# Fused two-layer trunk: the scaled norm shift of layer 0 added by GpSimd in place of two TensorE products per block, three buffers of down weights, MLP norms five places apart

### Which function is being tuned?

```python
# S = 4096 tokens, D = 1024, FFN_DIM = 2816, alpha = (2*DEPTH)**0.25
def pool_mixer(x, pool_w, layer_scale):        # windows 2, 4, 8, 16 over four channel groups
    for g, w in enumerate(POOL_WINDOWS):
        ...
        outs.append(mean - xf[..., sl])        # a constant added to x drops out here
    y = jnp.einsum('bsgc,gcd->bsgd', pooled, pool_w).reshape(B, S, D)
    return y * layer_scale

def conv_ffn(x, w_up, conv_w, conv_b, w_down):
    u = x @ w_up
    u = sum(up[:, j:j + S] * conv_w[j] for j in range(CONV_WIDTH)) + conv_b
    gate, val = jnp.split(u, 2, axis=-1)
    return (jax.nn.silu(gate) * val) @ w_down

for layer in range(DEPTH):
    y = hybrid_mixer(x, ...) if layer % 2 == 0 else pool_mixer(x, ...)
    x = layer_norm(alpha * x + y, ln_mix_g[layer], ln_mix_b[layer])
    y = conv_ffn(x, ...)
    x = layer_norm(alpha * x + y, ln_ffn_g[layer], ln_ffn_b[layer])
```

### Which lines change?

In layer 0 the product of ones and `brow` is gone from `pool2`, with the tiles and the setup that split alpha times the shift into three bf16 rows. Instead the shift is loaded in float32 to all partitions (`ab`), scaled by alpha on DVE in place 14, and added to each block on GpSimd right after the product with `ga`; only then is `ag` signalled, for which the additions of the linear map wait. Down weights go through three buffers where they had four. Block q of a tile starts its norm at place 36 + 5q where it was 37 + 4q (tile 14: 36 + 3q where it was 37 + 3q). In the mixer the attention values of a round wait for each PSUM bank on its own, and the first transposes wait for fewer of the constants that GpSimd builds.

```diff
--- before.py
+++ after.py
@@ -540,11 +540,11 @@
         e.wait_ge(s("PT"), u + 1)
         if n == 0:
             e.wait_ge(s("PTm"), i + 1)
-            if i:
-                e.wait_ge(s("onorm"), 2 * i)
             if i == 0:
                 e.wait_ge(s("const"), 17)
         for h in range(4):
+            if n == 0 and i and h % 2 == 0:
+                e.wait_ge(s("onorm"), 2 * i - 1 + h // 2)
             acc = ps[3 + h // 2][:, (h % 2) * 129:(h % 2) * 129 + 129]
 
             op = e.matmul(acc, M.PT[u % 6][:, h * 128:(h + 1) * 128], M.vck[:, kb, 0:129], start=n == 0 and h % 2 == 0, stop=n == i and h % 2 == 1)
@@ -580,7 +580,7 @@
         elif kind == "B":
             j, h = key[1], key[2]
             if j == 0:
-                e.wait_ge(s("const"), 17)
+                e.wait_ge(s("const"), 11)
             e.wait_ge(s("xs%d" % (j % 4)), 16 * (j // 4 + 1))
             for c in range(4):
                 op = e.transpose(b[:, c * 128:(c + 1) * 128], M.xs[j][:, (4 * h + c) * 128:(4 * h + c + 1) * 128], M.idf[:])
@@ -1110,14 +1110,14 @@
 NPAIR = 22
 NPL = NTL * NPAIR
 PA, PB = 14, 25
-LN0 = 37
-HR, WR, XR = 25, 4, 7
+LN0 = 36
+HR, WR, XR = 25, 3, 7
 LAST = NPL + 3
 END = NPL + 14
 
 
 def ln_place(T, q):
-    return LN0 + (3 * q if T == NTL - 2 else 4 * q)
+    return LN0 + (3 * q if T == NTL - 2 else 5 * q)
 
 
 def live(n):
@@ -1160,11 +1160,10 @@
     A.off = M.o_tab
     F.ga = A.alloc("ga", [128, D], F32)
     F.pw = A.alloc("pw", [128, 8, 256], BF16)
-    F.brow = A.alloc("brow", [128, D], BF16)
+    F.nb = [A.alloc("nb", [128, D], BF16)]
     F.Wc = A.alloc("Wc", [128, 4, 128], BF16)
     F.Wc0 = A.alloc("Wc0", [128, 4, 128], BF16)
     F.Wp = A.alloc("Wp", [128, 4, 16], BF16)
-    F.one = A.alloc("one", [128, 128], BF16)
     F.cw = A.alloc("cw", [128, 2, 44, 4], F32)
     F.halo = A.alloc("halo", [128, 22, 2, 2], F32)
     F.corr = A.alloc("corr", [128, 22, 2, 2], F32)
@@ -1198,17 +1197,13 @@
     F.xr = [A.alloc("xr", [128, D], F32) for _ in range(XR)]
     F.g1 = A.alloc("g1", [128, D], F32)
     F.b1 = A.alloc("b1", [128, D], F32)
-    F.nb = [A.alloc("nb", [128, D], BF16) for _ in range(2)]
+    F.ab = A.alloc("ab", [128, D], F32)
+    F.nb.append(A.alloc("nb", [128, D], BF16))
     F.pT = A.alloc("pT", [128, 8, 128], BF16)
 
-    A.off = M.o_xT0
-    F.beta = A.alloc("beta", [128, D], F32)
-    F.rest = A.alloc("rest", [128, D], F32)
-    assert A.off <= M.o_xT1
     A.off = M.o_qk[0]
     F.stg = A.alloc("stg", [128, 8, 256], F32)
     F.lsb = A.alloc("lsb", [128, D], F32)
-    F.hi = [A.alloc("hi", [128, D], BF16) for _ in range(2)]
     assert A.off <= M.o_qk[1]
     A.off = M.o_wq
     F.idf = A.alloc("idf", [128, 128], F32)
@@ -1235,8 +1230,7 @@
         wait_queries(e, s, M)
         e.wait_ge(s("pv"), G0(28))
         wait_full(e, s, M, ("K", 27, 1))
-        e.dma_start(out=F.beta[:], in_=io["ln_ffn_b0"].partition_broadcast(128)).then_inc(s("beta"), 16)
-        e.dma_start(out=F.ga[:], in_=io["ln_ffn_g0"].partition_broadcast(128)).then_inc(s("beta"), 16)
+        e.dma_start(out=F.ga[:], in_=io["ln_ffn_g0"].partition_broadcast(128)).then_inc(s("ga_in"), 16)
         e.dma_start(out=F.stg[:], in_=io["pool_w"].rearrange("g (cc p) d -> p (g cc) d", p=128)).then_inc(s("pw_in"), 16)
         e.dma_start(out=F.lsb[:], in_=io["lscale"].partition_broadcast(128)).then_inc(s("pw_in"), 16)
         e.dma_start(out=F.gcol[:], in_=io["gcol0"]).then_inc(s("pw_in"), 16)
@@ -1244,7 +1238,7 @@
             e.dma_start(out=F.cw[:, l, :, :], in_=io["cwb%d" % l]).then_inc(s("cw"), 16)
     if (i, p) == (30, 10):
         wait_full(e, s, M, ("O", NB - 1))
-        e.wait_ge(s("vset"), 12)
+        e.wait_ge(s("vset"), 9)
         for b in range(2):
             e.wait_ge(s("xb%d" % b), 32)
         sp_input(e, s, F, io, 0)
@@ -1266,9 +1260,7 @@
     if (i, p) == (28, 11):
         wait_queries(e, s, M)
         e.memset(F.corr[:], 0.0).then_inc(s("corr"), 2)
-        e.memset(F.brow[:], 0.0).then_inc(s("pm"), 1)
-        e.memset(F.mh[:], -0.5).then_inc(s("pm"), 1)
-        e.memset(F.one[:], 1.0).then_inc(s("pm"), 1)
+        e.memset(F.mh[:], -0.5).then_inc(s("pm"), 3)
         e.memset(F.idf[:], 1.0).then_inc(s("pm"), 1)
         e.iota(F.rci[:], pattern=[[1, 128]], base=1, channel_multiplier=0).then_inc(s("pm"), 1)
     if (i, p) == (28, 15):
@@ -1312,29 +1304,12 @@
 def dve_ffn_setup(e, s, F, i, p):
 
     if (i, p) == (28, 16):
-        e.wait_ge(s("beta"), 32)
+        e.wait_ge(s("ga_in"), 16)
         e.tensor_scalar(F.ga[:], F.ga[:], ALPHA, None, op0=ALU.mult).then_inc(s("vset"), 1)
-        e.tensor_scalar(F.beta[:], F.beta[:], ALPHA, None, op0=ALU.mult).then_inc(s("bsplit"), 1)
-    elif (i, p) == (28, 18):
-        e.wait_ge(s("bsplit"), 1)
-        e.tensor_copy(F.hi[0][:], F.beta[:]).then_inc(s("bsplit"), 1)
-        e.wait_ge(s("bsplit"), 2)
-        e.tensor_tensor(F.rest[:], F.beta[:], F.hi[0][:], op=ALU.subtract).then_inc(s("bsplit"), 1)
     elif (i, p) == (29, 4):
         for g in range(4):
             e.wait_ge(s("rcn_min"), g + 1)
             e.reciprocal(F.rcn[g][:], F.rcn[g][:]).then_inc(s("rcn_inv"), 1)
-    elif (i, p) == (29, 6):
-        e.wait_ge(s("bsplit"), 3)
-        e.tensor_copy(F.hi[1][:], F.rest[:]).then_inc(s("bsplit"), 1)
-        e.wait_ge(s("bsplit"), 4)
-        e.tensor_tensor(F.rest[:], F.rest[:], F.hi[1][:], op=ALU.subtract).then_inc(s("bsplit"), 1)
-    elif (i, p) == (29, 16):
-        e.wait_ge(s("bsplit"), 5)
-        e.wait_ge(s("pm"), 5)
-        e.tensor_copy(F.brow[0:1, :], F.hi[0][0:1, :]).then_inc(s("vset"), 1)
-        e.tensor_copy(F.brow[32:33, :], F.hi[1][32:33, :]).then_inc(s("vset"), 1)
-        e.tensor_copy(F.brow[64:65, :], F.rest[64:65, :]).then_inc(s("vset"), 1)
     elif (i, p) == (29, 18):
         e.wait_ge(s("pw_in"), 48)
         for j in range(8):
@@ -1421,13 +1396,12 @@
         if half == 0:
             e.wait_ge(s("pT"), 2 * B + 2)
             if B == 0:
-                e.wait_ge(s("vset"), 12)
+                e.wait_ge(s("vset"), 9)
         else:
             e.wait_ge(s("padd"), 2 * B + 1)
-        e.matmul(ps[3][:, :], F.one[:], F.brow[:, half * 512:(half + 1) * 512], start=True, stop=False)
         for g in (2 * half, 2 * half + 1):
             for cc in range(2):
-                op = e.matmul(ps[3][:, (g % 2) * 256:(g % 2 + 1) * 256], F.pT[:, 2 * g + cc, :], F.pw[:, 2 * g + cc, :], start=False, stop=g % 2 + cc == 2)
+                op = e.matmul(ps[3][:, (g % 2) * 256:(g % 2 + 1) * 256], F.pT[:, 2 * g + cc, :], F.pw[:, 2 * g + cc, :], start=cc == 0, stop=cc == 1)
         op.then_inc(s("p2"), 1)
 
     for n in range(END):
@@ -1514,8 +1488,6 @@
         for T, q, B in blocks_at(n, 1):
             if T < 8:
                 e.wait_ge(s("nm"), B + 1)
-                if B == 0:
-                    e.wait_ge(s("vset"), 12)
                 if B >= 2:
                     e.wait_ge(s("p1"), 2 * B)
                 e.activation(F.nb[B % 2][:], F.xr[B % XR][:], AF.Copy).then_inc(s("nb"), 1)
@@ -1611,6 +1583,9 @@
                 pool_add(B, 1)
         if n < NPL:
             taps(n, 0)
+        if n == 14:
+            e.wait_ge(s("ab_in"), 16)
+            e.tensor_scalar(F.ab[:], F.ab[:], ALPHA, None, op0=ALU.mult).then_inc(s("vset"), 1)
         half_pass(n, 0)
         for T, q, B in blocks_at(n, 0):
             stats(B, F.st[B % 4], "fbn", "res", 8 * T + 4 + q + 1, "nm")
@@ -1694,11 +1669,14 @@
             x = F.xr[B % XR]
             if T < 8:
                 e.wait_ge(s("nb"), B + 1)
-                e.wait_ge(s("vset"), 12)
+                e.wait_ge(s("vset"), 10)
+                e.tensor_tensor(x[:], x[:], F.ga[:], op=ALU.mult).then_inc(s("xg"), 1)
+                e.wait_ge(s("xg"), B + 1)
+                e.tensor_tensor(x[:], x[:], F.ab[:], op=ALU.add).then_inc(s("ag"), 1)
             else:
                 e.wait_ge(s("vec1"), 64)
                 e.wait_ge(s("nm"), B + 1)
-            e.tensor_tensor(x[:], x[:], F.ga[:], op=ALU.mult).then_inc(s("ag"), 1)
+                e.tensor_tensor(x[:], x[:], F.ga[:], op=ALU.mult).then_inc(s("ag"), 1)
         for T, q, B in blocks_at(n, 5):
             if T < 8:
                 x = F.xr[B % XR]
@@ -1788,6 +1766,7 @@
                 e.wait_ge(s("mr%d" % b), 32 * (NB // 2))
                 e.wait_ge(s("xb%d" % b), 16 * (NB // 2))
             sp_input(e, s, F, io, 1)
+            e.dma_start(out=F.ab[:], in_=io["ln_ffn_b0"].partition_broadcast(128)).then_inc(s("ab_in"), 16)
             e.dma_start(out=F.g1[:], in_=io["ln_mix_g1"].partition_broadcast(128)).then_inc(s("vec1"), 16)
             e.dma_start(out=F.b1[:], in_=io["ln_mix_b1"].partition_broadcast(128)).then_inc(s("vec1"), 16)
         for T, q, B in blocks_at(n, 7):
```

### What does the profiler show before the change?

The page is one execution under the profiler, slowest core; times in us unless marked ns, Lnnn a source line. Parts: engine busy times, 40 slices in busy tenths (PEclk is TensorE's granted clock), DMA queues, the critical chain, the costliest instruction groups (busy, mean ns, idle before and its releaser), DMA issues.

```text
span 2949.3 us, 54982 instructions; the slowest of 8 cores (2928.8 to 2949.3 us)
## 1 busy us (share of the span) xinstructions
PE 2797.2 (95%) x15672; PEld 1380.7 (47%) x15672; DVE 2039.0 (69%) x3428; ACT 1442.0 (49%) x2987; POOL 1178.1 (40%) x1442
## 2 busy tenths in 40 slices
PE   6899999999999999999999999999999999999997
PEld 3444555555655444444444444444444444444443
DVE  4556665555455867777777787777777777777776
ACT  3344555555656544454555444454444444444442
POOL 2344443333334323444445354444443433334334
PEclk9789999999999999999999999999999999999999
DMA  9528887674555532433334232554333233233232
GB/s 192 98 65 129 151 138 125 110 121 85 100 130 138 151 90 73 99 90 97 93 91 93 90 93 89 160 177 101 101 111 97 95 92 108 95 93 111 94 111 100
DMA packets 267667, 322.81 MB, mean 109 GB/s; under 512 B 106416, under 2 KB 227504, under 8 KB 265648
## 3 DMA queue, kind: packets, MB, share of 16 engines
q1 hardware_dynamic: 249712, 254.52, 29.5%
q0 software_dynamic: 17664, 64.77, 16.2%
HBM read 276.00 MB, written 109.05 MB: 131 GB/s over the span
## 4 chain that ended last, share of the span: by engine, by line
PE 82%; DVE 7%; issue 5%; ACT 2%; DMA 2%; POOL 1%; SPq 1%; DVEq 0%; ACTq 0%; POOLq 0%; another core or an unknown queue 0%
PE psb L1369 37%; PE psb L1386 17%; PE psb L579 5%; PE psb L550 4%; PE psb L665 4%; PE psb L569 4%; PE psb L535 3%; PE psb L536 3%; DVE u L1537 2%; DMA win<-w_in 1%; DVE u L1539 1%; PE psb L611 1%; DVE u L1545 1%; ACT xr L1481 1%; PE psb L1430 1%
## 5 line engine op out<-in xcount | busy, mean ns | idle before, releaser
L1369 PE MATMUL psb<-xT,wup 128*128 128x512 bf16 x5632 | 1328.0, 379 | 2.0 <-DVE u L1539 2.0
L1475 ACT ACTIVATE u<-psb,cw 128x512 f32<-128x512 f32 x704 | 545.7, 775 | 859.6 <-PE psb L1369 855.5
L1369 PEld LDWEIGHTS psb<-xT,wup 128*128 128x128 bf16 x5632 | 546.1, 98 | 639.2 <-issue 6.8
L1656 POOL TENSOR_TENSOR hT<-u 128x512 bf16<-128x512 f32 x352 | 447.8, 1272 | 933.3 <-ACT u L1503 933.0
L1537 DVE SCALAR_TENSOR_TENSOR u<-psb,cw,u 128x511 f32<-128x511 f32 x704 | 524.7, 745 | 331.0 <-ACT halo L1476 329.9
L1386 PE MATMUL psb<-wdn,hT 128*128 128x512 bf16 x2728 | 700.7, 380 | 14.9 <-DVE xr L1553 12.3
L1539 DVE SCALAR_TENSOR_TENSOR u<-psb,cw,u 128x510 f32<-128x510 f32 x704 | 526.8, 748 | 75.0 <-DVE u L1537 1.4
L1386 PEld LDWEIGHTS psb<-wdn,hT 128*128 128x128 bf16 x2728 | 266.0, 98 | 341.5 <-issue 24.3
L757 ACT ACTIVATE PT<-psb 128x512 bf16<-128x512 f32 x528 | 302.9, 596 | 241.7 <-PE psb L536 238.7
L1503 ACT ACTIVATE u<-u 128x512 f32<-128x512 f32 x352 | 221.2, 628 | 142.2 <-DVE u L1545 142.1
L550 PE MATMUL psb<-vck,PT 128*128 128x129 bf16 x2112 | 188.7, 221 | 21.8 <-DVE yO L898 12.6
(11 more groups left out here) (234 smaller groups left out, 2803.7 us busy)
## 6 DMA issues: line engine op xcount, KB each, us to landing
wdn<-wdn_bf SPq DMA_DIRECT2D x341, 256.0 KB, 2.8
xr<-x SPq DMA_DIRECT2D x96, 512.0 KB, 3.9
x<-xr SPq DMA_DIRECT2D x64, 512.0 KB, 3.1
wup_bf<-w_up POOLq DMA_DIRECT2D x16, 1408.0 KB, 17.5
wup<-wup_bf SPq DMA_DIRECT2D x20, 1024.0 KB, 10.4
out<-xr SPq DMA_DIRECT2D x32, 512.0 KB, 3.6
wdn_bf<-w_dn POOLq DMA_DIRECT2D x8, 1408.0 KB, 16.6
x1b<-xr POOLq DMA_DIRECT2D x32, 256.0 KB, 4.8
```

What stands on the lines that cost most here:

```text
L1369: op = e.matmul(ps[U % 3][:, :], F.wup[j // 4][:, half, c, c0:c0 + 128], F.xT[T % 2][:, c, :], start=c == 0, stop=c == 7)
L1475: e.activation(F.u[n % 3][:, half, :], ps[U % 3][:, :], AF.Identity, bias=F.cw[:, T // 8, jj, 3:4], scale=F.cw[:, T // 8, jj, 2:3]).then_i ...
L1656: e.tensor_tensor(F.hT[n % HR][:], F.u[n % 3][:, 0, :], F.u[n % 3][:, 1, :], op=ALU.mult).then_inc(s("hT"), 1)
```

### How fast was the old version?

| | before |
|---|---|
| times of 3 runs, us | 2949.61, 2967.51, 3314.46 (median 2967.51) |
| the profiled execution, us | 2950.89 (span of its slowest core 2949.3) |
| PE busy | 2797.2 us (95%) |
| DVE busy | 2039.0 us (69%) |
| ACT busy | 1442.0 us (49%) |
| POOL (GpSimd) busy | 1178.1 us (40%) |
| chain that ended last | PE 82%, DVE 7%, issue 5%, ACT 2%, DMA 2%, POOL 1% |
| granted TensorE clock by core | 0.983 to 0.993 |

### Did it help?

The kernel now needs 2.7% less time.

The changed kernel took 2878.66 us (median) where the kernel before took 2959.41 us on the same chip. One of the four runs of either kernel was disturbed (3314 and 3371 us, the cores of one die at a lower granted clock than the others); without it the ratio is 0.9732, 95% interval 0.9678 to 0.9787: 2.7% faster, some 79 us. The forecast was 2927 us in a range of 2900 to 2958 us.

The account below looks back on a forecast made before the run. TensorE, busy for 95% of the span, was taken to bound the kernel where the change acts. 15 + 14 + 4 - 3 = 30 us off 2951 to 2968 us gave about 2927 us, range 2900 to 2958 us.

Parts of the forecast that it names:

- Products of ones taken off TensorE: Layer-0 pooling: 64 products of 128x512 removed from PE, worth 15 us (24 at most), all on the path.
- Waits saved by the spacing: Layer-0 norm blocks five places apart: 14 us saved of PE's 36 us waiting for nb and pT over 32 blocks.
- The shift on GpSimd stays off the path: Layer-0 norm: 32 additions moved to GpSimd, 2.35 us each, 75 us of GpSimd time, expected off the path.
- Mixer waits: In the mixer, waiting for each PSUM bank alone saves about 4 us of PE's 12.6 us wait.
- The earlier first transposes save nothing: In the mixer, the earlier transposes save nothing, as the next block's load holds them.
- Three buffers of down weights: MLP down weights, landing in 2.8 us and asked for over two places ahead: 0 to 3 us lost.

### Why was the prediction right in its mechanism and wrong in its size?

The cause of the gain is the spacing of the norm blocks. Before, with blocks of 128 tokens starting four places apart (a tile of 512 tokens has 22 places), the second norm of one block met the first norm of the next on DVE, ACT and GpSimd; the steps that TensorE needs came late, and it waited. Five apart, with the first block at place 36, they don't meet. The kernel before with this spacing and nothing else took 2878.4 us where it took 2937.5 us: 59 us, against about 79 us for the whole change on another chip. The forecast was 30 us in all.

A tile's time below is that from its first up product to the next tile's first, for a layer-0 tile in full work.

- **Products of ones taken off TensorE, forecast 15 us: right.** A tile takes 124.0 us with the new spacing and the products, 122.2 us with the whole change. That is 1.8 us for eight products, 0.22 us each, and 13 us over all tiles.
- **Waits saved by the spacing, forecast 14 us: this step failed.** The mechanism was named, and then it was priced as 14 of the 36 us that the pooling products wait, with the wait of the linear map for DVE's addition left as it was. These products wait for two copies by ACT: `nb`, their input, and `pT`, the earlier ones' result taken out of PSUM. In fact the waits for `nb` (26.9 us) and for the addition (16.0 us) vanished and that for `pT` fell from 10.0 to 2.7 us. The spacing took a tile from 131.4 to 124.0 us and saved 59 us in all. Two errors were in it. First, all three waits come from steps of the neighbouring block that stand ahead in the engines' queues. With the neighbour's second normalisation alone moved behind `nb` in ACT's order, the wait for `nb` fell from 26.9 to 0.7 us, the tile to 128.0 us and the whole by 25 us; the addition's wait follows, by the trace of before, a DVE step of the neighbour that waits for GpSimd. The trace of before had the control for all of it: block q=0 of each tile, the only one with no neighbour four places ahead, cost its own products and nothing more, which is also why there were 20 waits for `nb` in a stretch with 27 blocks, three of every four. Second, the waits that the profile lists are less than what the tiles lost: 9.6 us a tile, 77 us in eight, against 65 us listed over the span, the down projection's included.
- **The shift on GpSimd stays off the path: right, but only by the spacing.** At five apart the extra 2.35 us a block cost nothing that shows. With everything else of the change and four apart the kernel took 3012 us, 2.5% more than before, tiles 139 to 142 us. There GpSimd has three long steps in a row, DVE waits up to 3.7 us for the last of them with the addition of the linear map behind it in its queue, and TensorE waits for that addition, 77 us in all. The forecast treated the two parts as terms to be added. They aren't: the spacing is worth 7.4 us a tile without GpSimd's addition and about 18 us with it, slower products after the long waits included. "Two places later, so off the path" counts only the step's own dependency. In the run with four apart the queue ahead of the linear map's addition held it up.
- **Mixer waits, forecast 4 us: borne out.** The wait for the two PSUM banks fell from 12.6 to 6.9 us. On one chip, with all cores at a granted clock of 0.98 to 0.99 in the mixer, the MLP starts at 940.8 us with the old mixer and at 934.4 to 936.2 us with the changed one, about 5 us earlier. The medians of the first two traces are equal (960 us to the first gate product) because more cores of the changed kernel's had the lower clock of 0.96 there. Which of the mixer's edits gave the 5 us was not taken apart.
- **The earlier first transposes save nothing: agrees with the waits.** That for the constants fell from 9.3 to 6.9 us, that for the input blocks rose from 5.2 to 8.4 us.
- **Three buffers of down weights, forecast 0 to 3 us lost: right at zero.** TensorE has no wait for them in the changed kernel, and they land in 2.7 us.
- **Not foreseen: 0.9 us lost in each layer-1 tile, 5 us in five tiles.** With the first block at place 36, statistics fall between the two pairs of residual additions that free the banks of the down projection. With the start put back to 37, five apart, the layer-1 tile returned from 114.9 to 114.0 us. The start at 36 wins 2.7 us of it back behind the last tile's first product (155.8 against 158.5 us).

That it is the meeting of steps and not the distance was shown by the run with five apart and the second norm one lag (one place) later, which brings the old meetings back: 3.7% slower than before, tiles 144 to 147 us. A first form of the theory, that it suffices to keep equal steps of two blocks apart, fell: with four apart and the second norm shifted by one lag the tiles took 137 to 139 us, because the shifted normalisation, waiting for GpSimd, now stood ahead of the `pT` copy on ACT. What remains open is how the 6.2 us a tile that are not ACT's order divide between DVE and GpSimd.

### What carries over to other kernels?

Where several blocks in flight share in-order engines, write out for each place of the schedule which steps of which blocks meet, and ask of each queue whether a step that must wait stands ahead of one that the bounding engine needs; the busy shares (DVE 78%, GpSimd 47% of the stretch here) don't tell. Look for a block in the trace that has no neighbour: the difference to the others is what respacing can win. Here it was 9.6 us a tile, and respacing won 7.4; the 2.2 us left stand in other places. Don't add the worth of a respacing and of work moved to another engine; price the moved work in the place where it will stand. Before comparing the starts of a stage in two traces, compare the granted clock of what ran before it.

### What did the runs show of the hardware?

**A small VectorE operation can be held until a long GpSimd one ends.** The correction of the first columns (`u` + `corr`, 128x4 float32, both inputs in SBUF) takes 0.17 us as a rule. In the changed kernel's trace (core 3):

```profile
1654.02 2.35 POOL L1673 TENSOR_TENSOR xr<-xr,ga 128x1024 f32<-128x1024 f32 x1 [1.80 <-ACT nb L1493]
...
1654.92 1.47 DVE L1517 TENSOR_TENSOR u<-u,corr 128x4 f32<-128x4 f32 x1
```

It ends at 1656.39 us and GpSimd's product at 1656.37 us. On this core 32 of these corrections start during such a product, and all end within 0.03 us of its end. The taps, which read one input from PSUM and one from SBUF, keep their 0.74 us beside such a product. The Trainium skill says the same, in SBUF — State Buffer, section "Who interferes with whom": a VectorE instruction with two SBUF inputs contends with a GpSimd instruction that reads SBUF, and whoever comes second is blocked until the other's end. This case's traces agree, 1.47 us against 0.17 us.

**After waits of about 4 us TensorE ran at the lower of its two clocks for a time.** With four apart and the second norm one lag later, 8 up products after a wait of 3.98 us took 3.55 us, where 8 take 1.89 us as a rule, and the granted clock from 1705.0 to 1709.2 us was 0.59. With four apart and all else as changed, 4 up products after a wait of 3.70 us took 1.91 us. Over stretches of 200 us with such waits the granted clock was 0.94 to 0.99 against 1.00 in the kernels before and after, whose longest waits in these tiles are 1.5 us. So part of what those runs lost is clock and not waiting: in the first of them at most 1.7 us behind each of 24 waits, an estimate of up to 40 us. It explains no part of the gain in the tiles.
